# A blocked inverse in a bidirectional RWKV layer: the first product of each level over four array quarters, and the fill work split in two

## The diff under test

The first family of a direction goes to two banks instead of one. Heads 0 to 3 go from each half of the rows to the same half of the columns, as before; heads 4 to 7 go to the other half, into a second bank, and the four products of a turn alternate over the four quarters. ScalarE copies the first bank in one piece and the second in two pieces of 64 partitions that exchange the halves. The second family waits for the two banks separately. The pair of scores is issued in two halves, one between the families and one behind the second; the wait for its banks goes with the first half. Bank counts and GpSimd's waits follow. VectorE's code is unchanged.

```diff
-    STAGES += [(f"am{_s}", {2: 6, 6: 6}), (f"inv{_s}", {0: 5, 3: 5, 1: 5, 5: 5}),
+    STAGES += [(f"am{_s}", {2: 6, 6: 6}), (f"inv{_s}", {0: 5, 7: 5, 3: 5, 4: 5, 1: 5, 5: 5}),
+P_BANKS = ((0, 7), (3, 4))
...
-            def pair_products(s, p):
+            def pair_products(s, p, half):
 
                 d = p // 2 if p < 4 else p - 4
                 ch = d if s == 0 else 1 - d
-                for b in FILL_BANKS:
-                    take(pe, f"am{s}", b, p)
-                for j in range(2 * (p % 2), 2 * (p % 2) + 2) if p < 4 else range(4):
+                if half == 0:
+                    for b in FILL_BANKS:
+                        take(pe, f"am{s}", b, p)
+                for j in (2 * (p % 2) + half,) if p < 4 else range(2 * half, 2 * half + 2):
...
-                def diagonal(out, d, lhs, rhs):
-
+                def four_quarters(d):
+                    for hd in range(4):
+                        for to, b in enumerate(P_BANKS[d]):
+                            for q_ in range(2):
+                                r64, o64 = (lo64, hi64)[q_], (lo64, hi64)[q_ ^ to]
+                                u_ = 8 * d + 4 * to + hd
+                                ins = mm(ps[b][o64, H * hd:H * hd + H], lhsT=NL[r64, u_, :], rhs=Xw[r64, u_, :], start=True, stop=True)
+                            if hd == 3:
+                                ins.then_inc(full[b], 1)
+
+                def two_quarters(d, lv, bx):
                     for hd in range(HEADS):
-                        for q_ in range(2):
-                            r64 = slice(H * q_, H * q_ + H)
-                            ins = mm(out[r64, H * hd:H * hd + H], lhsT=lhs[r64, 8 * d + hd, :],
-                                     rhs=rhs[r64, 8 * d + hd, :], start=True, stop=True)
-                    return ins
-
-                pair_products(s, 0)
+                        if hd % 4 == 0:
+                            evacuated(pe, f"inv{s}", P_BANKS[d][hd // 4], lv - 1)
+                        for r64 in (lo64, hi64):
+                            ins = mm(ps[bx][r64, H * hd:H * hd + H], lhsT=XT[r64, 8 * d + hd, :], rhs=Pw[r64, 8 * d + hd, :],
+                                     start=True, stop=True)
+                    ins.then_inc(full[bx], 1)
+
+                for half in range(2):
+                    pair_products(s, 0, half)
                 for lv in range(1, N_LEV):
                     for d in range(2):
-                        b = 3 * d
                         pe.wait_ge(nl_ready, s * 2 * N_LEV + lv * 2 + d + 1)
 
                         if lv == 1:
                             pe.wait_ge(x_first, 2 * s + d + 1)
                         else:
                             evacuated(pe, f"inv{s}", (1, 5)[d], lv - 2)
-                        take(pe, f"inv{s}", b, lv - 1)
-                        diagonal(ps[b], d, NL, Xw).then_inc(full[b], 1)
+                        for b in P_BANKS[d]:
+                            take(pe, f"inv{s}", b, lv - 1)
+                        four_quarters(d)
+                    pair_products(s, lv, 0)
                     for d in range(2):
-                        b, bx = 3 * d, (1, 5)[d]
-                        evacuated(pe, f"inv{s}", b, lv - 1)
+                        bx = (1, 5)[d]
                         if lv > 1:
                             pe.wait_ge(xt_ready, turned_back(s, lv - 1, d))
                         take(pe, f"inv{s}", bx, lv - 1)
-                        diagonal(ps[bx], d, XT, Pw).then_inc(full[bx], 1)
-                    pair_products(s, lv)
+                        two_quarters(d, lv, bx)
+                    pair_products(s, lv, 1)
...
-                        got(act, f"inv{s}", 3 * d, use)
-                        A(Pw[:, 8 * d:8 * d + 8, :], ps[3 * d][:, :].rearrange("p (i n) -> p i n", n=H), ACT.Copy)\
-                            .then_inc(evac[3 * d], 1)
+                        b, bs_ = P_BANKS[d]
+                        got(act, f"inv{s}", b, use)
+                        A(Pw[:, 8 * d:8 * d + 4, :], ps[b][:, 0:T].rearrange("p (i n) -> p i n", n=H), ACT.Copy).then_inc(evac[b], 1)
+                        got(act, f"inv{s}", bs_, use)
+                        A(Pw[0:H, 8 * d + 4:8 * d + 8, :], ps[bs_][H:P, 0:T].rearrange("p (i n) -> p i n", n=H), ACT.Copy)
+                        A(Pw[H:P, 8 * d + 4:8 * d + 8, :], ps[bs_][0:H, 0:T].rearrange("p (i n) -> p i n", n=H), ACT.Copy)\
+                            .then_inc(evac[bs_], 1)
```

More of the change, by code:

```diff
@@ L93 @@
           ("shift", {0: 4, 1: 3, 2: 3, 3: 3, 5: 1, 6: 1}), ("kkn", {5: 1, 6: 1}), ("lora", {7: 3, 5: 3, 6: 2}),
-          ("aq", {b: 1 for b in (7, 5, 6, 0, 1, 2)}), ("toks", {5: 3, 6: 3}), ("bq0", {0: 1, 1: 1, 3: 1, 7: 1})]
+          ("aq", {b: 1 for b in (7, 5, 6, 0, 1, 2)}), ("toks", {5: 3, 6: 3}), ("norms5to12", {4: KD + 8}), ("bq0", {0: 1, 1: 1, 3: 1, 7: 1})]
 for _s in range(2):
-    STAGES += [(f"am{_s}", {2: 6, 6: 6}), (f"inv{_s}", {0: 5, 3: 5, 1: 5, 5: 5}),
+    STAGES += [(f"am{_s}", {2: 6, 6: 6}), (f"inv{_s}", {0: 5, 7: 5, 3: 5, 4: 5, 1: 5, 5: 5}),
                (f"wv{_s}", {0: 1, 3: 1, **({7: 1, 5: 1} if _s else {})}), *(() if _s else (("bq1", {5: 1, 6: 1, 0: 1, 3: 1}),)), (f"far{_s}", {1: 1, 2: 1}),
@@ L740, in build @@
         block = ctx.enter_context(nc.Block())
+        assert FILLS["inv0"][4] == 13 + FT // 2 + KD + 4
         def norm_fill(r):
-            return r + (FT // 2 if r else 0) + (KD + 4 if r >= 5 else 0)
+            return r + (FT // 2 if r else 0) + (KD + 4 if r >= 5 else 0) + (2 * (N_LEV - 1) if r >= 13 else 0)
         def sums(r):
@@ L1030, in _ @@
                     if s:
-                        got(pool, "inv0", 3 * d, 4)
+                        got(pool, "inv0", P_BANKS[d][1], 4)
                     if d == 0:
@@ L1042, in _ @@
                         else:
-                            got(pool, f"inv{s}", 3 * d, lv - 2)
+                            got(pool, f"inv{s}", P_BANKS[d][1], lv - 2)
                         level_part(s, d, lv)
```

## The program it belongs to

```python
def step(S, inp):
    r_t, w_t, k_t, v_t, kk_t, a_t = inp
    s_kk = jnp.einsum('bhij,bhj->bhi', S, kk_t)
    S = (S * w_t[:, :, None, :]
         - s_kk[..., None] * (a_t * kk_t)[:, :, None, :]
         + v_t[..., None] * k_t[:, :, None, :])
    return S, jnp.einsum('bhij,bhj->bhi', S, r_t)
S0 = jnp.zeros((B, H, N, N), jnp.float32)
_, y = lax.scan(step, S0, xs, reverse=reverse)
```

## Baseline

| | |
|---|---|
| time, median of 3 | 1896.51 us (1896.05 to 1898.7) |
| profiled execution, its own time | 1896.65 us |
| its span | 1894.8 us |
| TensorE matmul busy | 1702.4 us (90%) |
| VectorE busy | 917.2 us (48%) |
| ScalarE busy | 304.3 us (16%) |
| GpSimd busy | 166.5 us (9%) |
| chain that ended last | PE 68%, DMA 20%, DVE 7% |
| 64x64 products of the levels (L1798) | 1280 instructions, 1216.6 to 1288.1 us |

### Its profile

The page is one execution under the profiler, slowest core; times in us unless marked ns, Lnnn a source line. Parts: engine busy times, 40 slices in busy tenths (PEclk is TensorE's granted clock), DMA queues, the critical chain, the costliest instruction groups (busy, mean ns, idle before and its releaser), DMA issues.

```text
span 1894.8 us, 30687 instructions
## 1 busy us (share of the span) xinstructions
PE 1702.4 (90%) x12632; PEld 1365.5 (72%) x12632; DVE 917.2 (48%) x1848; ACT 304.3 (16%) x691; POOL 166.5 (9%) x159
## 2 busy tenths in 40 slices
PE   8999999899999999999999999999999765655656
PEld 3788889899888989679999998887787221211214
DVE  4766667987886466643677035954432000000001
ACT  2200000011210002432111123423323000000001
POOL 3000000000123410000000011640000000000000
PEclk9999999999999999999999999999999877887888
DMA  9343343765763204126545864202378999999997
GB/s 378 143 133 133 133 129 116 252 237 188 294 220 109 89 29 173 45 86 228 190 162 177 274 238 134 90 26 91 111 320 354 434 431 431 431 432 432 431 431 306
DMA packets 47337, 428.25 MB, mean 226 GB/s; under 512 B 5395, under 2 KB 6004, under 8 KB 16124
## 3 DMA queue, kind: packets, MB, share of 16 engines
q1 hardware_dynamic: 37584, 389.07, 53.1%
q10 hardware_dynamic: 9644, 37.59, 5.8%
HBM read 425.59 MB, written 1.05 MB: 225 GB/s over the span
## 4 chain that ended last, share of the span: by engine, by line
PE 68%; DMA 20%; DVE 7%; issue 2%; ACT 2%; POOL 0%; SPq 0%; POOLq 0%; DVEq 0%; ACTq 0%
DMA arena<-experts_ring_dram 19%; PE bank L1082 17%; PE bank L1216 14%; PE bank L1266 9%; PE bank L1312 6%; PE bank L1723 3%; PE bank L1412 3%; PE bank L1410 3%; PE bank L1798 2%; PE bank L2113 2%; PE bank L1590 1%; DMA arena<-Falt_dram 1%; ACT arena L2417 1%; DVE tiny L3345 1%; PE bank L1465 1%
## 5 line engine op out<-in xcount | busy, mean ns | idle before, releaser
L1082 PE MATMUL bank<-arena 128*128 128x128 f32 (+1 forms) x2208 | 355.6, 323 | 0.5 <-ACT arena L2638 0.5
L1082 PEld LDWEIGHTS bank<-arena 128*128 128x128 f32 x2208 | 325.5, 192 | 28.4 <-issue 1.8
L2113 PE MATMUL bank<-arena 128*32 128x512 f32 x1400 | 214.5, 768 | 144.1 <-DMA arena<-experts_ring_dram 144.1
L2113 PEld LDWEIGHTS bank<-arena 128*32 128x32 f32 x1400 | 58.4, 136 | 293.3 <-issue 293.2
L1216 PE MATMUL bank<-arena 128*128 128x256 f32 x880 | 193.9, 379 | 0.0
L1216 PEld LDWEIGHTS bank<-arena 128*128 128x128 f32 x880 | 167.1, 190 | 23.1 <-issue 0.5
L1266 PE MATMUL bank<-arena 128*128 128x128 f32 x1456 | 162.9, 275 | 0.0
L1266 PEld LDWEIGHTS bank<-arena 128*128 128x128 f32 x1456 | 162.8, 192 | 0.1
L3754 DVE TENSOR_TENSOR arena<-arena,bank 128x512 f32<-128x512 f32 x8 | 5.5, 688 | 241.0 <-PE bank L2113 241.0
L1312 PE MATMUL bank<-arena 128*128 128x128 f32 x880 | 102.7, 275 | 0.0
L1312 PEld LDWEIGHTS bank<-arena 128*128 128x128 f32 x880 | 100.7, 192 | 0.2
(11 more groups left out here) (533 smaller groups left out, 2443.8 us busy)
## 6 DMA issues: line engine op xcount, KB each, us to landing
arena<-dense_dram SPq DMA_DIRECT2D x169, 1024.0 KB, 4.9
arena<-experts_ring_dram SPq DMA_DIRECT2D x41, 4096.0 KB, 27.0
arena<-ada_rest_dram ACTq DMA_DIRECT2D x56, 512.0 KB, 4.1
arena<-experts_dram SPq DMA_DIRECT2D x18, 1024.0 KB, 9.0
arena<-ada_head_dram SPq DMA_DIRECT2D x8, 1024.0 KB, 24.8
arena<-experts_dram SPq DMA_DIRECT2D x10, 512.0 KB, 9.5
arena<-tokens_dram ACTq DMA_DIRECT2D x1, 2048.0 KB, 22.1
arena<-experts_ring_dram SPq DMA_DIRECT2D x1, 2048.0 KB, 23.9
```

The lines of the kernel that those rows point to most:

```text
L1082: ins = mm(out, lhsT=w, rhs=rhs(k), start=k == 0, stop=k == k_tiles - 1)
L2113: ins = mm(ps[banks[half]][32 * e:32 * e + 32, :], lhsT=lhs[:, 2 * kp + par, CAP * e:CAP * e + CAP], rhs=slab[e][par][:, half * 512:half * ...
```

## Measured

The kernel now needs 0.53% more time.

| | before | after |
|---|---|---|
| median | 1897.17 us (1896.05 to 1898.7, 5 runs) | 1907.85 us (1907.4 to 1908.19, 5 runs) |
| ratio | | 1.0053, 95% interval 1.0042 to 1.0065 |
| span of the profiled execution | 1894.8 us | 1905.9 us |
| VectorE busy | 917.2 us | 917.3 us |
| ScalarE busy | 304.3 us | 315.1 us |

The change is slower by 10.7 us. In the profiled executions the spans differ by 11.1 us. First the chain of waits of the kernel after, two consecutive levels of the second set (start, duration, what ran); it answers to the earlier trace rows. L1747 and L1750 are the pair scores, L1803 the four quarters, L1812 the second family, L3595 the subtraction, L3598 the transpose, L3578 the masked copies.

What follows compares the result with a forecast made beforehand. TensorE was taken as the limit before, 4.94 us a level; after, a 5.95 us ring with VectorE. Losses of 4.1 us in the second set and 3.6 in the first gave +7.7 us: 1904.2 us, range 1901.0 to 1907.0.

Steps and rivals of the forecast that it cites:

- the four quarters save 0.85 us per level: First product family on TensorE: 64 instructions in 1.09 us instead of 1.94, on each of ten levels, 8.5 us.
- the half pair closes a ring between the engines: Between families, the first half pair waits for VectorE's masked copies of the preceding pair, a wait hidden before.
- the ring is 5.95 us: Masked copies' end, 0.14 us to TensorE, half pair 0.53, second product 0.97, 0.16 to VectorE, its 4.15: 5.95 us.
- the first level comes out even (+0.1): First level: the preceding masked copies end at 1266.02, so the level was to change by only +0.1.
- 4.1 us for the second set, 3.6 for the first: Levels two to five lose 1.0 us each; the first set loses less, with half a pair less behind its last product.
- nothing is absorbed later: The weight stream reaches its full 431 GB/s only later, is at 26 to 111 GB/s here; no loss absorbed.
- ScalarE's extra copies fit inside TensorE's stall: In the levels, ScalarE's added copies were to fit inside the stall; no size of their own given.

## Review

### Why the prediction was right or wrong

**The cause.** The change is slower (1907.85 against 1897.17 us) because half a pair of scores, the fill work of each inverse level, was moved ahead of the second products, into banks that VectorE empties of the preceding pair only at the end of its level, by its masked copies. There are ten levels, five in each of two sets; in each, TensorE does a first and a second family of products and a pair of scores. From the second level of a set on, a level now lasts 6.11 us instead of 4.94. With that move alone, on the kernel before, the time was 1907.41 against 1895.93 us: the loss comes without any four quarters. With the pairs in two sets of banks by turns, so that the move brings no wait, it was 1899.89 us. The wait is thus worth 7.5 us; of the 4.0 us that stay, 3.4 are counted in levels of 5.28 us, whose products are cut into more pieces. Without the move the four quarters made the kernel 2.0 us faster, 1893.96 us.

The forecast was a loss of 7.7 us, 1904.2 us with a range of 1901.0 to 1907.0; the loss is 10.7. Its direction and its mechanism were right. Its sum was 3.0 us too small, and the steps below say where.

**Step: the four quarters save 0.85 us per level.** Right for the products: 64 instructions in 1.09 us instead of 1.94. It hardly reaches the time. With the wait in place, the first family is not on the chain of levels two to five; without it, ScalarE's copies hold back the second family (2.58 us instead of 1.94), so a level goes from 4.94 to 4.84 us only.

**Step: the half pair closes a ring between the engines.** Right. The ring was forecast as masked copies' end, 0.14 us to TensorE, half a pair, second product of one direction, subtraction and the rest of VectorE's 4.15 us. The trace shows just this order in levels two to five, with VectorE's part at 4.15 us (1279.74 to 1283.89) and TensorE idle for 1.15 to 1.41 us ahead of the half pair. With VectorE's masked copies moved ahead of one transpose of 0.71 us, so that the transpose leaves the ring, the level fell from 6.11 to 5.46 us and the kernel from 1907.85 to 1901.52 us.

**Step: the ring is 5.95 us. This is the main term that was mis-sized; it measured 6.11.** The error lies between the start of the half pair and the subtraction: 1.66 us in the forecast (0.53 for half a pair, 0.97 for the product, 0.16 to VectorE), 1.82 in the trace (1277.92 to 1279.74). Half a pair was taken as half of 1.06 us, 0.53; it measured 0.63 up to the start of the next product. The other 0.06 us lies behind that start. Half a pair also takes 0.63 us in the kernel with two sets of banks, where nothing waits, and a family of products 2.01 us instead of 1.94. So the cut itself makes the pieces longer than their share of an uncut stream, and a duration read in the middle of such a stream was the wrong price. Why a cut costs this, no run shows. Eight steps of 0.16 us are 1.3 us of the 3.0 that were missing.

**Step: the first level comes out even (+0.1).** Too low by 0.25 to 0.35: from the start of the set to the first subtraction it is 4.55 us instead of 4.20 in the second set, 4.63 instead of 4.19 in the first. Most of it is the same stretch from the half pair to the subtraction. The two sets make 0.6 us.

**Step: 4.1 us for the second set, 3.6 for the first.** Measured by the chains 5.05 and 5.7. The second set is explained by the two terms above: 4 x 0.16 + 0.25 = 0.9. The first set has 4 x 0.16 + 0.34, and 1.0 us more between its first and its third level, where two steps took 6.78 and 6.42 us instead of 6.11: there the granted clock of TensorE had fallen. The forecast had no such term. Whether the executions that were timed but not profiled had it is open: they took 1907.4 to 1908.19 us, the profiled one 1907.67.

**Step: nothing is absorbed later.** Right: the second set's levels end 10.6 us later than before, and the span is 11.1 us longer.

**Step: ScalarE's extra copies fit inside TensorE's stall.** Right for this change, where no piece of the second family waits for them in levels two to five; they become the limit when the stall is taken away (the 4.84 us above).

**The range.** Its upper end, 1907.0, left too little room: the terms that were wrong, the half pair, the product behind it and the clock, could each only add, and the first two were priced at their pace in a dense stream.

### What to carry to other kernels

Fill work that is moved forward on one engine must be asked what it waits for at its new place: not its inputs alone, but who empties its output buffers, and how late in that engine's order. If the emptying engine's next task depends on work behind the fill, a hidden wait becomes a ring, and the ring's length, not the busy time, is the new period. A product made faster is worth only as much as the copy behind it can follow, and a copy cut along the partitions need not be cheaper: here ScalarE took 0.38 us for 64 partitions as for 128.

### What the runs showed of the hardware

Cutting a stream of products costs by itself: with the pairs cut in two and no wait a level took 5.28 us instead of 4.94, which is 0.17 us for each of the two further passages between 64x64 and 64x128 products.

The granted clock fell though TensorE's wait was only 1.40 us. Busy time in stretches of the kernel after (microseconds, with the number of instructions, of PE, PEld, DVE, ACT and POOL, then the granted clock, the DMA share and GB/s); the first four lie in the first set, the last row covers the second set's levels:

```profile
1222.00:1224.00 2.00, 0.60 (x34) 0.49 (x33) 1.82 (x3) 1.91 (x6) 2.00 (x2) 1.00 0.00 0
1224.00:1226.00 2.00, 2.00 (x33) 1.67 (x34) 0.00 (x0) 0.17 (x1) 0.41 (x1) 0.70 0.03 8
1226.00:1228.00 2.00, 2.00 (x40) 1.94 (x38) 1.40 (x2) 0.00 (x0) 0.00 (x0) 0.50 0.00 0
1228.00:1229.00 1.00, 1.00 (x24) 0.61 (x24) 0.72 (x2) 0.00 (x0) 0.00 (x0) 0.89 0.00 0
...
1269.00:1301.00 32.00, 24.83 (x719) 20.78 (x721) 19.80 (x32) 11.42 (x30) 10.39 (x9) 1.00 0.01 3
```

Behind a stretch in which TensorE was busy for 0.60 of 2.00 us, with one wait of 1.40 us, the clock went to half, 1.2 of 2.4 GHz, and came back by 1229. In that time the 64 instructions of the second family took 3.54 us instead of 2.08. Waits of the same length in the second set brought no fall: there the granted clock was 1.00 throughout, as it was in the levels of the kernel before with the pair split alone. What decides between the two, no run shows.
